# Block gates of a recurrent mixer: six heads' f32 products written as three f32r products, and one tap per quad moved from VectorE to ScalarE

**Profile.** One profiled execution on the slowest core, in us unless ns is written; L12 is line 12 of the kernel. 1 busy time (PEld: TensorE's weight loads), 2 busy tenths in 40 slices (PEclk: granted clock), 3 DMA queues, 4 the chain that ended last, 5 costly groups with the idle time before them and its releaser, 6 DMA issues.

```text
span 599.0 us, 10838 instructions; the slowest of 8 cores (596.1 to 599.0 us)
## 1 busy us (share of the span) xinstructions
PE 587.4 (98%) x3988; PEld 557.0 (93%) x3988; DVE 473.9 (79%) x770; ACT 387.6 (65%) x603; POOL 78.0 (13%) x182
## 2 busy tenths in 40 slices
PE   8999999999999999999999999999999999999996
PEld 7988889889899898899999999999999999999995
DVE  4798999999999999987999979877666666654532
ACT  6559989978988977769655566656444544444420
POOL 5401011021021144400033300000000000000000
PEclk8999999999999999999999999999999999999998
DMA  8893701521410241074465578655656556635502
GB/s 237 249 240 93 179 14 52 132 55 59 77 52 1 22 135 43 30 201 141 118 219 201 176 238 240 223 152 194 190 179 188 191 181 180 176 137 176 182 1 72
DMA packets 28455, 84.23 MB, mean 141 GB/s; under 512 B 3828, under 2 KB 10100, under 8 KB 28276
## 3 DMA queue, kind: packets, MB, share of 16 engines
q1 hardware_dynamic: 27396, 81.94, 46.4%
q10 hardware_dynamic: 1008, 1.60, 1.0%
HBM read 82.38 MB, written 1.15 MB: 139 GB/s over the span
## 4 chain that ended last, share of the span: by engine, by line
PE 80%; ACT 6%; DMA 5%; DVE 5%; issue 3%; SPq 1%; ACTq 0%; DVEq 0%
PE ps L467 72%; PE ps L555 7%; DMA ic<-dt 3%; DMA x<-dx 1%; DMA wraw<-dw 1%; DVE ring L950 1%; ACT xh L672 1%; DVE ra L1082 1%; DVE ra L1154 1%; ACT a L735 0%; DVE ic L1015 0%; ACT L740 0%; ACT L729 0%; ACT L717 0%; DVE ic L1033 0%
## 5 line engine op out<-in xcount | busy, mean ns | idle before, releaser
L467 PE MATMUL ps<-xh,ring 128*128 128x416 f32 (+3 forms) x1288 | 296.8, 324 | 0.9 <-DVE ic L1283 0.8
L467 PEld LDWEIGHTS ps<-xh,ring 128*128 128x128 f32 x1288 | 216.7, 189 | 6.5 <-issue 4.0
L467 PE MATMUL ps<-xl,ring 128*128 128x260 f32 (+3 forms) x716 | 202.4, 314 | 0.0
L950 DVE TENSOR_TENSOR ring<-wraw,ring 128x1024 fp32r<-128x1024 f32 x122 | 147.0, 1216 | 18.2 <-ACT ring L662 18.1
L467 PE MATMUL ps<-yh,ring 128*128 128x260 f32 x848 | 154.8, 282 | 0.0
L662 ACT ACTIVATE ring<-wraw 128x1024 fp32r<-128x1024 f32 x122 | 125.7, 1047 | 19.1 <-DMA wraw<-dw 19.1
L467 PEld LDWEIGHTS ps<-yh,ring 128*128 128x128 f32 x848 | 132.1, 189 | 0.0
L467 PEld LDWEIGHTS ps<-xl,ring 128*128 128x128 f32 x716 | 125.9, 189 | 4.4 <-issue 3.3
L467 PE MATMUL ps<-yl,ring 128*128 128x260 f32 x424 | 120.3, 284 | 0.0
L1015 DVE SCALAR_TENSOR_TENSOR ic<-tb,cst,ic 128x416 f32<-128x416 f32 (+1 forms) x120 | 77.2, 643 | 4.0 <-DVE ic L1015 0.5
L467 PEld LDWEIGHTS ps<-yl,ring 128*128 128x128 f32 x424 | 79.6, 188 | 0.0
(11 more groups left out here) (167 smaller groups left out, 600.7 us busy)
## 6 DMA issues: line engine op xcount, KB each, us to landing
wraw<-dw SPq DMA_DIRECT2D x122, 512.0 KB
x<-dx SPq DMA_DIRECT2D x32, 208.0 KB, 7.1
wraw<-dt SPq DMA_DIRECT2D x12, 416.0 KB
ra_odd<-dt SPq DMA_DIRECT2D x3, 416.0 KB
x<-dx SPq DMA_DIRECT2D x6, 200.0 KB, 9.2
gw<-dgw SPq DMA_DIRECT2D x1, 1024.0 KB, 10.0
rstd<-drow SPq DMA_DIRECT2D x4, 208.0 KB, 5.8
dy<-ic ACTq DMA_DIRECT2D x2, 260.0 KB, 2.3
```

What stands on the lines that cost most here:

```text
L467: mm = nc.tensor.matmul(out, wt[:, c * P:(c + 1) * P], v, start=(first and q == 0), stop=(last and q == 2))
L950: V.tensor_tensor(lo, wraw[:, r % RAW, :], hi.bitcast(f32), SUB).then_inc(raw_used[r % RAW], 1)
```

**Timings so far.**

- time, median of 3 runs: 600.17 us (599.4 to 668.81)
- profiled execution: 600.99 us; span 599.0 us on its slowest core
- PE busy: 587.4 us (98%)
- DVE busy / ACT busy: 473.9 us (79%) / 387.6 us (65%)
- chain that ended last: PE 80%, ACT 6%, DMA 5%, DVE 5%
- granted TensorE clock, all cores: 0.993 to 0.998
- conv first tap, 416 columns: DVE L1008 0.49 us; ACT L753 0.72 us
- conv other taps, DVE L1015: 0.64 us
- drain of `xa`, DVE L989: 0.58 us

**Reference program.**

```python
proj = xn @ w_in                                   # xn = RMSNorm(x); x_a is the first quarter
c_a  = b + w[0]*xe[:, 0:T] + w[1]*xe[:, 1:1+T] + w[2]*xe[:, 2:2+T] + w[3]*xe[:, 3:3+T]   # 4-tap causal conv of x_a
r = sigmoid(einsum('bthi,hij->bthj', c_a heads, w_r) + b_r)      # 8 heads of 128 channels
i = sigmoid(einsum('bthi,hij->bthj', c_a heads, w_i) + b_i)
log_a = 8 * r * log_sigmoid(lam);  a = exp(log_a);  mult = sqrt(-expm1(2*log_a))
h_t = a_t * h_(t-1) + mult * (i * c_a)             # associative scan over time
... # pooling branch, gated merge, output projection, SwiGLU of width 2816, final norm
```

**Change tried.** The gates of heads 12, 16, 20, 24, 28 and 32 (the first head of quads 3 to 8) are made by the three-product helper on high and low parts. ScalarE writes the high part of their input (416 columns) after the quad's decays and ahead of its roots, VectorE the low part one tap after that; the parts lie in `yh` and `yl`, which are unused until the mixer's end. The gate weights of the two heads concerned (256 columns each) are split once. The first tap of each quad's last head, from n = 11 on, goes from VectorE to ScalarE, where it stands at the quad's end, behind the load of the sigmoid table and ahead of the next quad's sigmoids and, at a refill, ahead of the next block's `xh`.

```diff
+SPLIT_QUADS = range(3, QUADS - 1)
+SPLIT_HEADS = (0, 4)
+ACT_FIRST = 2
...
+def is_split(n):
+    return n // 4 in SPLIT_QUADS and n % KT in SPLIT_HEADS
...
 # TensorE, gates(n)
+                if is_split(n):
+                    pe.wait_ge(gw_lo, len(SPLIT_HEADS))
+                    pe.wait_ge(gate_lo, split_count(n))
+                    for q, s in enumerate(("gr", "gi")):
+                        free((s, n))
+                        mm = product(bank((s, n))[:, used(n)], gate_weights(h, 0), gate_weights(h, 1), q,
+                                     gate_input(n, 0), gate_input(n, 1), True, True)
+                        mm.then_inc(ready, 1)
+                    return
...
 # ScalarE
+            def gate_weight_hi(h):
+                act.wait_ge(gates_in, 16)
+                A(gate_weights(h, 0), gw[:, h, :, :].rearrange("p q c -> p (q c)"), ACT.Copy).then_inc(gw_hi, 1)
+
+            def gate_input_hi(n):
+                if is_split(n):
+                    act.wait_ge(tap, 3 * n + 3)
...
+                    A(gate_input(n, 0), ic[:, n % KT, used(n)], ACT.Copy).then_inc(gate_hi, 1)
...
+                if p < QUADS:
+                    gate_input_hi(4 * p)
                 roots(g)
                 if p < QUADS:
                     conv_first(4 * p + 2)
...
                     A(warm[:, 0:1], epsc[:], ACT.Sigmoid)
+                    if p >= ACT_FIRST:
+                        conv_first(4 * p + 3)
...
 # VectorE
+            def gate_weight_lo(h):
+                dve.wait_ge(gw_hi, SPLIT_HEADS.index(h) + 1)
+                V.tensor_tensor(gate_weights(h, 1), gw[:, h, :, :].rearrange("p q c -> p (q c)"), gate_weights(h, 0).bitcast(f32), SUB).then_inc(gw_lo, 1)
+
+            def gate_input_lo(n):
+                if is_split(n):
+                    dve.wait_ge(gate_hi, split_count(n))
+                    V.tensor_tensor(gate_input(n, 1), ic[:, n % KT, used(n)], gate_input(n, 0).bitcast(f32), SUB).then_inc(gate_lo, 1)
...
                     conv_edge(n - 1)
-                    conv_first(n - 1)
+                    if p <= ACT_FIRST:
+                        conv_first(n - 1)
                     for i in (1, 2, 3):
                         scaled_lo(b, i + 1)
                         conv_tap(n - 1, i)
...
                     conv_tap(n + 1, 1)
+                    gate_input_lo(n)
                     one_less(m + 2)
```

More of the change, by code:

```diff
@@ L148, with split_count @@
 FREED = {QUADS - 1: range(NH - 8, NH - 6), QUADS: range(NH - 6, NH - 4)}
+SPLIT_QUADS = range(3, QUADS - 1)
[3 more added lines that the diff above has]
+    return n // 4 in SPLIT_QUADS and n % KT in SPLIT_HEADS
+def split_count(n):
+    return sum(is_split(i) for i in range(n + 1))
 def width(n):
@@ L221, in build @@
             sem(n) for n in ("xb_kept", "wsum", "d_done", "d_fixed", "d_hi", "d_lo"))
+        gw_hi, gw_lo, gate_hi, gate_lo = (sem(n) for n in ("gw_hi", "gw_lo", "gate_hi", "gate_lo"))
         sig_a, sig_b, yb_hi, merged, m_hi, m_lo = (
@@ L241, in bank, with gate_weights, gate_input @@
             return ps[:, BANK[name] % 8, :]
+        def gate_weights(h, lo):
+            c = len({i % 4 for i in SPLIT_HEADS}) * W + 2 * P * SPLIT_HEADS.index(h)
+            return (yh, yl)[lo][:].rearrange("p k c -> p (k c)")[:, c:c + 2 * P]
+        def gate_input(n, lo):
+            c = (n % 4) * W
+            return (yh, yl)[lo][:].rearrange("p k c -> p (k c)")[:, c:c + width(n)]
         def drain(name):
@@ L753, in conv_first @@
                 A(ic[:, h, used(n)], tb[:, n % 3, CH:CH + width(n)], ACT.Identity, bias=cst[:, CB, h:h + 1], scale=cst[:, CW0 + CH, h:h + 1]).then_inc(conv_base, 1)
+            def gate_weight_hi(h):
[4 more added lines that the diff above has]
+                    act.wait_ge(tap, 3 * n + 3)
+                    if n >= NH - KT:
+                        act.wait_ge(conv_fixed, n % KT + 1)
+                    A(gate_input(n, 0), ic[:, n % KT, used(n)], ACT.Copy).then_inc(gate_hi, 1)
             def states_hi(g):
@@ L814, in _ @@
             norms(0)
-            for n in range(4, NE):
+            for n in range(4, NE - 1):
                 split_hi(n)
+            for h in SPLIT_HEADS:
+                gate_weight_hi(h)
+            split_hi(NE - 1)
             act.wait_ge(lam_done, 1)
@@ L1022, in conv_rest @@
                 conv_edge(n)
-                conv_first(n)
+                if n < 4 * ACT_FIRST + 3 or n % 4 < 3:
+                    conv_first(n)
                 for i in (1, 2, 3):
@@ L1275, in _ @@
                         forced(g, 0)
+                    if p == 2:
+                        for h in SPLIT_HEADS:
+                            gate_weight_lo(h)
                     conv_tap(n + 2, 1)
```

**Outcome.** About level: a run takes 0.43% more time than it did.

The changed kernel takes 602.08 us (median of 5 runs, 601.55 to 603.56) against 599.67 us before, a ratio of 1.0043 with a 95% interval of 1.0032 to 1.0054: by that ratio slower by 2.6 us, give or take 0.7 us. A few executions of a kernel fall in a slower state, as the 668.81 us of the kernel before; the medians are of all executions, the ratios of the others alone. The median span of the eight cores of the profiled executions went from 596.9 to 598.9 us.

The account below looks back on a forecast made before the run. The prediction took TensorE to bound the stretch, with VectorE close behind (busy 30.4 of 32 us). It summed 600.2 + 2.0 (refills) - 0.6 (other quads), less a little for VectorE's missing tap, to 601.0 us, between 598.4 and 603.4.

Parts of the forecast that it names:

- Six heads save 0.27 us each: Gates of six heads on TensorE: two plain gates take 1.40 us, six f32r products 1.13; 1.6 us saved in all.
- VectorE's sum of work stays the same: On VectorE, eight first taps (3.9 us) go; six low parts of about 0.58 us and two of weights come.
- At a refill the tap's place is what costs, 0.6 us or a little more, and the first head's saving is lost at the third head: At three refills: input 1.7 us later behind the moved tap, fourth head's gates some 0.6 late; about 2.0 us together.
- If ScalarE's slack takes up the tap, the whole 1.6 us stays and the time is 598.6 us: Faster alternative for the moved tap on ScalarE: all TensorE saving stays, 598.6 us; no chance of its own given.
- The other three quads keep most of 0.8 us, about 0.6: Split quads without a refill: they keep about 0.8 us, of which late taps take perhaps a third; 0.6 us subtracted.
- A little comes back from VectorE's missing tap: VectorE's missing first tap gives back a little, unsized, taken off the net sum to reach 601.0 us.

**Why the prediction's time held and its cause did not.**

The prediction gave 601.0 us, between 598.4 and 603.4, within 2% at 0.98. Measured were 602.08 us against 599.67, ratio 1.0043 (1.0032 to 1.0054). The direction and the range held; the loss was forecast at 0.8 us and is 2.6 us. A range 5.0 us wide holds a loss of three times the size, so the time that came out right does not speak for the cause.

**The main cause.** The high and low parts of the gates' inputs and weights stand on VectorE and ScalarE ahead of work that TensorE waits for. With the split alone, every tap left on VectorE, the kernel takes 602.11 us, ratio 1.0041, as much as with the whole change; with the moved tap alone it takes 600.08 us, ratio 1.0010. In the refill quads VectorE's last tap for the third head ends 2.82 us behind the quad's first gate matmul instead of 2.37, while TensorE reaches that head 0.26 us sooner, and waits. Both parts are in this: the high part (0.53 us) makes ScalarE's roots 0.44 us late, and VectorE, which waited 0.25 us for them before, has the low part (0.59 us) to make meanwhile. In the whole change TensorE's weight loads for gates wait 6.7 us for VectorE's taps, against 1.5 us before.

Point by point:

- *Six heads save 0.27 us each.* It held: two f32 gates take 1.40 us and six f32r products 1.14, and the next head starts 0.26 us sooner. What didn't hold is that all 1.6 us are on the path that sets the end. With the parts made but the gates left plain f32 the kernel takes 603.03 us, ratio 1.0053; from head 8 on it loses 3.23 us where the whole change loses 2.84. So the faster products are worth 0.4 us of 1.6. In a refill quad the third head's wait grows by what the first head saves (0.35 us in the whole change, 0.09 us with the plain gates). The Trainium skill, "FP8 and Floating Point Precision", TensorE Precision Notes, says that true FP32 makes four passes through the array and that reduced-precision FP32 reads its operand truncated. The trace agrees in the main: a plain f32 matmul takes 2 x 0.35 us and an f32r one 0.189 us, 3.7 times less.
- *VectorE's sum of work stays the same*, and so no cost of its own was put down for its additions. This step failed. The sum did stay (474.5 against 473.9 us), but the work sits elsewhere. The low parts of the gate weights, 0.75 us once, stand right ahead of head 10's last tap; with the weights' split alone TensorE loses 0.64 us there, ratio 1.0011. The prediction gave them no price.
- *At a refill the tap's place is what costs, 0.6 us or a little more, and the first head's saving is lost at the third head.* As a size it held: a refill quad is 0.76 us longer, the saving included, against 0.67 forecast (2.0 us for three). As a cause it held for about half. With the tap moved alone the next input begins 1.7 us later behind the quad's first gate matmul, and VectorE's low parts of it 0.8 us later, as forecast; but VectorE no longer makes that tap (0.49 us) among them, so the fourth head's last tap ends only 0.40 us later and its gates start 0.21 us later, where 0.6 us was forecast. The tap alone costs a refill 0.32 us, the split alone 0.38 us net of its saving. Together they give 0.76, about the sum. With the tap put back on VectorE at the refills alone the kernel takes 601.27 us, ratio 1.0024, and a refill costs 0.38 us; with the splits of the refill quads taken out it takes 600.87 us, ratio 1.0021, and a refill costs 0.31 us.
- *If ScalarE's slack takes up the tap, the whole 1.6 us stays and the time is 598.6 us.* Wrong: with no tap on ScalarE at all but those that were there before, the time is 602.11 us. The waits for VectorE remain.
- *The other three quads keep most of 0.8 us, about 0.6.* Mis-sized. The two ordinary ones kept 0.43 us together. The third, in the last block, lost 0.28 us, and a moved tap near the end lost 0.24 us more, which shows in every kernel with that tap on ScalarE: there, with the tap moved alone, ScalarE waits 0.48 us for the drain and makes the tap before it empties the bank that TensorE needs behind head 37's gates, and TensorE's next weight load waits 0.63 us where it waited 0.16. Net 0.1 us lost where 0.6 was to be gained.
- *A little comes back from VectorE's missing tap.* The sum went 600.2 + 2.0 - 0.6 = 601.6, and 0.6 us was taken off for this without a row behind it. Something is there: in the two ordinary quads the split gains 0.43 us with the tap moved and 0.02 us without. But it was counted twice, since the gain of those quads was in the sum already.

Together: the gate weights 0.5, the refills 2.3 - 2.0 = 0.3, the other quads and the last tap 0.7, and the unfounded 0.6 make 2.1 us against a miss of 1.8 us; the stages' sum, 2.84, is itself 0.2 us above the chip's.

The last block's quad loses 0.58 us with the split alone and gains 0.22 us with the tap alone, so it is the split here too. The trace puts it down to the low part: VectorE makes it without waiting for the high part and does not wait for the roots afterwards, before or after, and from then on it is about 0.5 us later. The third head's gates had no slack to take that up. They already waited 0.76 us before, for VectorE's last tap and GpSimd's correction behind it (1.04 us), and with the whole change they wait 1.02 us. What the high part costs in the ordinary quads was not looked at.

**What to carry to other kernels.**

When one engine is busy 98% and the next waits for nothing over most of a stretch, look at how much earlier than needed each hand-over comes (one engine's result that another waits for), not at the sums. Here the third head's tap came about 0.4 us before its gates, and 0.53 us of work on ScalarE and 0.59 us on VectorE put in front of it turned a saving of 0.26 us into a loss. Moving equal work off an engine does not pay for work put on it if the two stand on different sides of a hand-over; put the new work right behind the hand-over (no run tried this here), or drop the saving there and keep it only where the rows show slack. By the table of stages the split pays in the two ordinary quads alone, 0.43 us, and the one-time split of the gate weights costs about as much where it stands, 0.48 us, so even that choice would only break even (an estimate from the stages). An instruction moved to another engine has to be priced by what it waits for there and by what that engine does next in order: ScalarE stood still 0.94 us for a drain, with the next block's input behind it.

**What the runs showed that was not expected.**

- The wait of a weight load overstates what a hand-over costs. In the refill quad the load ahead of head 22 shows 0.85 us of waiting for VectorE, yet the matmul behind it starts only 0.34 us later than without a wait (1.74 against 1.40 us from head to head): the load would have run ahead of the matmuls. Starts of matmuls, compared head by head, gave sums that agree with the timed runs within 0.3 us. The Trainium skill, "TensorE: Matmul & The Clock Gate", Step-by-step: what each phase is for, says that the engine's reorder window pulls weight loads ahead of running matmuls where the two do not conflict. The trace agrees: after, the loads for head 21's gates begin at 152.45 us, while head 20's last matmul (152.44 to 152.79) is running.
- The head to head differences repeat closely: three refills give 0.76, 0.75 and 0.76 us, and with the tap alone 0.32, 0.32 and 0.32. Effects of a tenth of a microsecond could be read from one profiled execution, though the five timed executions of the whole change spread over 2.0 us.
- The high part and the moved tap cost ScalarE 0.53 and 0.73 us and no table load: in the refill the high part runs between the decays and the load of the roots' table, which was there before. The Trainium skill, "ScalarE: Activation LUTs", Table sets: the hidden batching unit, says that copy and identity are in every set; the trace agrees.
